# mLSTM's small matmuls over all 128 rows of the array: keys padded with zeros per head, gate parts and gate table filled up with zero rows

### Which function is being tuned?

```python
bcum = jnp.cumsum(lf, -1)
dmat = jnp.where(tri, bcum[..., :, None] - bcum[..., None, :] + ic[..., None, :], -jnp.inf)
inter = bcum + m[..., None]
mt = jnp.maximum(jnp.max(dmat, -1), inter)
s = jnp.einsum('bhtd,bhsd->bhts', qc, kc) * jnp.exp(dmat - mt[..., None])
w_inter = jnp.exp(inter - mt)
num = jnp.einsum('bhts,bhse->bhte', s, vc) + w_inter[..., None] * jnp.einsum('bhtd,bhde->bhte', qc, C)
den = jnp.sum(s, -1) + w_inter * jnp.einsum('bhtd,bhd->bht', qc, n)
...
C_new = decay[..., None, None] * C + jnp.einsum('bhs,bhsd,bhse->bhde', wk, kc, vc)
```

### What was edited?

- `ak` (two tiles of 128 rows with two heads each) becomes `akp`, a tile per head: 64 rows of keys and 64 rows of zeros. VectorE copies the keys out of PSUM in two halves of 64 rows instead of one copy of 128, and a score matmul reads all 128 rows of keys and queries.
- `pcT` keeps its other 64 rows, as zeros; `selc` is filled with zero rows from 64 to 128 on the host. The matmuls of `pe_bc` and `pe_mlstm_w` read all 128 rows.
- GpSimd writes the zeros in each layer: five more memsets, one after the other, of 64 rows by 1024 bf16.
- `qw` moves to another place in SBUF, and the scores signal once per round and not twice.

The count of matmuls and their columns stay as they are.

```diff
-    m.ak, o = carve(g, o, [128, 2, T], BF16)
+    m.akp, o = carve(g, o, [128, 4, T], BF16)
...
-    sel = g.k["selc"][0:24, 16 + (2 * dr + j) * 128:144 + (2 * dr + j) * 128]
+    sel = g.k["selc"][:, 16 + (2 * dr + j) * 128:144 + (2 * dr + j) * 128]
     if dr == 0:
-        x = pe.matmul(pb, lhsT=sel, rhs=m.pcT[0:24, CH(c)], start=True, stop=True)
+        x = pe.matmul(pb, lhsT=sel, rhs=m.pcT[:, CH(c)], start=True, stop=True)
...
-        dve.tensor_copy(out=m.ak[:, ti - 2, CH(c)], in_=g.ps[ti % 2][:]).then_inc(s["ml_ak"])
+        dve.tensor_copy(out=m.akp[0:64, 2 * (ti - 2), CH(c)], in_=g.ps[ti % 2][0:64, :])
+        dve.tensor_copy(out=m.akp[64:128, 2 * (ti - 2) + 1, CH(c)], in_=g.ps[ti % 2][64:128, :]).then_inc(s["ml_ak"])
...
+    pool.wait_ge(s["ml_mem"], 3 * l + 3)
+    pool.memset(m.pcT[64:128, :], 0.0).then_inc(s["ml_zr"])
+    for h in range(4):
+        rows = slice(64, 128) if h % 2 == 0 else slice(0, 64)
+        pool.wait_ge(s["ml_zr"], 5 * l + h + 1)
+        pool.memset(m.akp[rows, h, :], 0.0).then_inc(s["ml_zr"])
+    pool.wait_ge(s["ml_zr"], 5 * l + 5)
...
-        pe.matmul(v4(pb), lhsT=m.pcT[:, TK(i)], rhs=k["selc"][0:64, 8 + y:16:2].unsqueeze(2).to_broadcast([64, 4, 128]),
+        pe.matmul(v4(pb), lhsT=m.pcT[:, TK(i)], rhs=k["selc"][:, 8 + y:16:2].unsqueeze(2).to_broadcast([128, 4, 128]),
                   start=False, stop=False)
         for n in range(4):
-            x = pe.matmul(pb[:, TK(n)], lhsT=k["selc"][0:64, 2 * n + y:2 * n + y + 1].to_broadcast([64, 128]), rhs=m.pcT[:, TK(i)],
+            x = pe.matmul(pb[:, TK(n)], lhsT=k["selc"][:, 2 * n + y:2 * n + y + 1].to_broadcast([128, 128]), rhs=m.pcT[:, TK(i)],
                           start=False, stop=n == 3)
...
-            rows = slice(64 * y, 64 * y + 64)
-            x = pe.matmul(g.ps[2 + y][:, TK(n)], lhsT=m.ak[rows, n % 2, TK(t)], rhs=m.aqT[rows, n % 2, TK(t)], start=True, stop=True)
-            if n == 3:
-                x.then_inc(s["ml_sp"])
+            x = pe.matmul(g.ps[2 + y][:, TK(n)], lhsT=m.akp[:, 2 * (n % 2) + y, TK(t)], rhs=m.aqT[:, n % 2, TK(t)], start=True, stop=True)
+    x.then_inc(s["ml_sp"])
```

More of the change, by code:

```diff
@@ L186, in tensors @@
     for nm, shp in (("lp", [128, NL, LPW]), ("cflags", [128, 4]), ("ident", [128, 128]), ("blockones", [128, 128]),
-                    ("tri", [128, 3, 128]), ("maskb", [128, 256]), ("selc", [64, 528]), ("ropeP", [128, 128]), ("ropeCS", [128, 2, T]), ("swamask", [128, 8, 384]),
+                    ("tri", [128, 3, 128]), ("maskb", [128, 256]), ("selc", [128, 528]), ("ropeP", [128, 128]), ("ropeCS", [128, 2, T]), ("swamask", [128, 8, 384]),
                     ("gmQ", [64, T]), ("gmK", [64, 1280]), ("fw1", [33, 128]), ("fw2", [128, 128]), ("fw3", [128, NL, 256]),
@@ L273, in arena_views @@
     m.kwp, o = carve(g, o, [128, 2, 4, 192], BF16)
-    m.qw, o = carve(g, o, [128, 2, 2, T], BF16)
     assert o <= 48 * 1024
@@ L285, in arena_views @@
     m.pcT, o = carve(g, o, [128, T], BF16)
-    m.pcT = m.pcT[0:64, :]
     m.AT, o = carve(g, o, [128, 2, 4, 128], BF16)
@@ L290, in arena_views @@
     m.wkm, o = carve(g, o, [128, 8, 8])
+    m.qw, o = carve(g, o, [128, 2, 2, T], BF16)
     assert o <= 72 * 1024
@@ L347 @@
         "fl_d ld_f ld_fw fl_pe fl_a fl_w fl_zh nm_sq nm_mm nm_ln nm_rs nm_mul nm_h ff_gu ff_sg ff_a rs_ps rs_x v_own "
-        "st_o ml_mem ml_pf ml_aq ml_ak ml_gp ml_gt ml_lf ml_cum ml_x ml_pc ml_pt ml_pct ml_wkl ml_wk ml_dec ml_dc ml_wb ml_we ml_qw0 ml_qw1 "
+        "st_o ml_mem ml_zr ml_pf ml_aq ml_ak ml_gp ml_gt ml_lf ml_cum ml_x ml_pc ml_pt ml_pct ml_wkl ml_wk ml_dec ml_dc ml_wb ml_we ml_qw0 ml_qw1 "
         "ml_st ml_av ml_mf ml_em ml_es ml_sc ml_scl ml_tk ml_kt ml_sg ml_go ml_va ml_e0 ld_C0 "
@@ L430, in pool_start @@
     pool.dma_start(out=k["maskb"].rearrange("p a b -> p (a b)"), in_=g.d["maskb"]).then_inc(s["ld_kb"], 16)
-    pool.dma_start(out=k["selc"][0:64, :], in_=g.d["selc"]).then_inc(s["ld_kb"], 16)
+    pool.dma_start(out=k["selc"][:], in_=g.d["selc"]).then_inc(s["ld_kb"], 16)
 def pe_start(g):
@@ L884, in pe_mlstm_w @@
         pe.wait_ge(s["ml_pct"], l + 1)
+        pe.wait_ge(s["ml_zr"], 5 * l + 5)
     if u < 2:
@@ L893, in pe_mlstm_w @@
     pb = g.ps[u % 2 if u < 4 else 7]
-    sel = g.k["selc"][0:24, 16 + (2 * dr + j) * 128:144 + (2 * dr + j) * 128]
+    sel = g.k["selc"][:, 16 + (2 * dr + j) * 128:144 + (2 * dr + j) * 128]
     if dr == 0:
-        x = pe.matmul(pb, lhsT=sel, rhs=m.pcT[0:24, CH(c)], start=True, stop=True)
+        x = pe.matmul(pb, lhsT=sel, rhs=m.pcT[:, CH(c)], start=True, stop=True)
     else:
         for t in range(4):
-            x = pe.matmul(pb[:, TK(t)], lhsT=sel, rhs=m.pcT[0:24, TK(7 - 4 * c - t)], start=True, stop=True)
+            x = pe.matmul(pb[:, TK(t)], lhsT=sel, rhs=m.pcT[:, TK(7 - 4 * c - t)], start=True, stop=True)
     x.then_inc(s["ml_wb"])
@@ L998, in act_mlstm_proj @@
     act.wait_ge(s["ml_pt"], l + 1)
-    act.activation(out=m.pcT, in_=g.ps[6].bitcast(BF16)[0:64, :], func=AF.Copy).then_inc(s["ml_pct"])
+    act.activation(out=m.pcT[0:64, :], in_=g.ps[6].bitcast(BF16)[0:64, :], func=AF.Copy).then_inc(s["ml_pct"])
     act_mlstm_t(g, l, 6)
@@ L1346, in dve_at @@
     dve, s, m = g.nc.vector, g.s, g.m
-    dve.wait_ge(s["ml_sp"], 16 * l + 2 * i + 2)
+    dve.wait_ge(s["ml_sp"], 8 * l + i + 1)
     dve.wait_ge(s["ml_ee"], 8 * l + i + 1)
@@ L2255, in _consts @@
     c["maskb"] = np.concatenate([np.where(r_ <= t_, 0.0, NEG), np.where(r_ >= t_, 0.0, NEG)], 1).astype(np.float32)
-    r64 = np.arange(64)[:, None]
+    r64 = np.arange(128)[:, None]
     of = np.concatenate([np.arange(8), np.arange(8)] + [2 * x + (p >= 64) for x in range(4)])
```

### What does the profiler show before the change?

The page is one execution under the profiler, slowest core; times in us unless marked ns, Lnnn a source line. Parts: engine busy times, 40 slices in busy tenths (PEclk is TensorE's granted clock), DMA queues, the critical chain, the costliest instruction groups (busy, mean ns, idle before and its releaser), DMA issues.

```text
span 1816.6 us, 24951 instructions; the slowest of 8 cores (1801.1 to 1816.6 us)
## 1 busy us (share of the span) xinstructions
PE 1648.5 (91%) x8988; PEld 781.3 (43%) x8988; DVE 625.0 (34%) x953; ACT 598.8 (33%) x945; POOL 275.3 (15%) x390
## 2 busy tenths in 40 slices
PE   4799999988877989999999999998787898999997
PEld 1344444554432344444444444455442234444443
DVE  2221211446756244112122111135675524412213
ACT  1231110544556516111033111064456651511102
POOL 1101100124501040000000110013440113000000
PEclk9999999975989799999999999997698879999999
DMA  9949865521522086565448976251160209344242
GB/s 192 178 75 166 134 109 96 97 38 33 102 38 35 12 145 111 105 108 100 78 73 153 162 133 110 49 97 39 34 123 17 47 5 165 63 88 75 48 80 93
DMA packets 44513, 163.83 MB, mean 90 GB/s; under 512 B 5471, under 2 KB 14792, under 8 KB 34794
## 3 DMA queue, kind: packets, MB, share of 16 engines
q0 software_dynamic: 30656, 143.93, 45.9%
q1 hardware_dynamic: 13738, 18.30, 3.2%
HBM read 296.68 MB, written 9.45 MB: 169 GB/s over the span
## 4 chain that ended last, share of the span: by engine, by line
PE 80%; ACT 7%; issue 5%; DVE 4%; DMA 3%; POOL 1%; ACTq 0%; DVEq 0%; SPq 0%; POOLq 0%
PE pp L707 17%; PE pp L689 16%; PE pp L691 16%; PE pp L807 6%; PE pp L1847 3%; PE pp L2046 3%; ACT sb_arena L1906 2%; PE pp L2124 2%; PE pp L801 2%; PE pp L1823 2%; DMA sb_slot<-wo 2%; PE pp L1826 2%; PE pp L537 1%; ACT sb_hT L613 1%; DVE sb_f32s L642 1%
## 5 line engine op out<-in xcount | busy, mean ns | idle before, releaser
L689 PE MATMUL pp<-sb_hT,sb_slot 128*128 128x512 bf16 x1408 | 338.2, 384 | 22.3 <-ACT sb_hT L613 22.3
L691 PE MATMUL pp<-sb_hT,sb_slot 128*128 128x512 bf16 x1408 | 337.6, 383 | 0.0
L707 PE MATMUL pp<-sb_arena,sb_slot 128*128 128x512 bf16 x1408 | 306.5, 379 | 4.8 <-DVE sb_arena L742 4.8
L742 DVE TENSOR_TENSOR sb_arena<-sb_arena,pp 128x512 bf16<-128x512 f32 x176 | 120.6, 687 | 511.2 <-ACT sb_arena L728 511.2
L728 ACT ACTIVATE sb_arena<-pp 128x512 f32<-128x512 f32 x176 | 104.6, 597 | 485.6 <-PE pp L691 485.5
L689 PEld LDWEIGHTS pp<-sb_hT,sb_slot 128*128 128x128 bf16 x1408 | 135.9, 98 | 185.9 <-issue 30.4
L691 PEld LDWEIGHTS pp<-sb_hT,sb_slot 128*128 128x128 bf16 x1408 | 139.3, 99 | 171.3 <-issue 9.1
L707 PEld LDWEIGHTS pp<-sb_arena,sb_slot 128*128 128x128 bf16 x1408 | 136.8, 98 | 168.6 <-issue 5.5
L593 ACT ACTIVATE sb_sqb<-sb_xT 128x512 bf16<-128x512 f32 x112 | 64.9, 621 | 310.2 <-DVE sb_xT L667 299.4
L667 DVE SCALAR_TENSOR_TENSOR sb_xT<-pp,sb_Gcoef,sb_xT 128x512 f32<-128x512 f32 x96 | 71.2, 750 | 264.5 <-PE pp L707 232.8
L1847 PE MATMUL pp<-sb_arena 128*128 128x512 bf16 (+3 forms) x272 | 88.0, 417 | 56.6 <-ACT sb_arena L1906 56.6
(11 more groups left out here) (218 smaller groups left out, 1668.6 us busy)
## 6 DMA issues: line engine op xcount, KB each, us to landing
sb_slot<-gu POOLq DMA_DIRECT2D x44, 1024.0 KB, 9.7
sb_arena<-w_ada POOLq DMA_DIRECT2D x72, 512.0 KB, 13.1
sb_slot<-dn POOLq DMA_DIRECT2D x32, 704.0 KB, 6.9
sb_slot<-dftF POOLq DMA_DIRECT2D x8, 1024.0 KB, 13.7
sb_slot<-dftG POOLq DMA_DIRECT2D x8, 1024.0 KB, 9.3
sb_xT<-xT SPq DMA_DIRECT2D x8, 512.0 KB, 27.7
sb_slot<-win POOLq DMA_DIRECT2D x4, 1024.0 KB, 9.6
sb_slot<-wo POOLq DMA_DIRECT2D x4, 1024.0 KB, 16.6
```

Source lines behind the costliest of these rows:

```text
L689: pe.matmul(pg[:], lhsT=s3[:, k, jj * 128:(jj + 1) * 128], rhs=g.hT[:, k, CH(c)], start=k == 0, stop=k == 7)
L691: i_ = pe.matmul(pu[:], lhsT=s3[:, k, 256 + jj * 128:256 + (jj + 1) * 128], rhs=g.hT[:, k, CH(c)], start=k == 0, stop=k == 7)
L707: i_ = pe.matmul(g.ps[(o + 2) % 6][:], lhsT=s3[:, j, :], rhs=g.aT[:, j, CH(c)], start=j == 0, stop=j == NFF - 1)
L742: dve.tensor_tensor(out=g.aT[:, 2 * i + jj, CH(c)], in0=g.sg[:, u % 3, :], in1=g.ps[2 * (u % 3) + 1][:], op=ALU.mult).then_inc(s["ff_a"])
```

### How long did it take before?

| | before |
|---|---|
| time, median of 3 (lowest to highest) | 1813.69 us (1811.49 to 1816.99) |
| the profiled execution: its time, and the span of its slowest core | 1817.63 us, 1816.6 us |
| spans of the 8 cores in it | 1801.1 to 1816.6 us |
| TensorE busy, share of the span | 1648.5 us, 91% |
| VectorE, ScalarE, GpSimd busy | 34%, 33%, 15% |
| mean granted TensorE clock, by core | 0.931 to 0.939 |

### Did it help?

The kernel now needs 0.68% less time.

The changed kernel took 0.9932 of the time before (95% interval 0.9904 to 0.9960), which is 12.3 us off the 1813.69 us, about 1801.4 us; the execution profiled below took 1797.76 us. In some executions, of the kernel before as well, all four cores of a die (0 to 3, or 4 to 7) are granted a lower clock and the time is some per cent longer; these are left out of every ratio here, and a die in that state is not read from a profile.

A forecast was written before the change was run, and what follows sets the result against it. TensorE at half clock was taken to bound the loops, VectorE at full clock. Gain 12 - 3 - 2 = 7 us on the loop, some 2 us more for the slowest core: 1805 us predicted, range 1794 to 1812 us.

The forecast's parts named there:

- the rows of the array that a matmul reads count for the clock: mLSTM loop of eight rounds: matmuls filling only 24 or 64 rows keep TensorE at 0.50; full rows bring the clock back.
- A round of about 4.4 us at full clock, set by VectorE: In the loop, VectorE's 3.75 us of work at a busy share of 3.41/4 makes a round 1.2 us less than 5.62.
- Return of the clock two or three rounds into the loop: With full rows, TensorE's clock comes back that late, leaving five rounds of eight to gain in each layer.
- Five rounds of each loop: In the loops of two layers, five of eight rounds each get 1.2 us shorter, 12 us in all.
- late rounds that had the clock back before: Late in the loop the old kernel already sees the clock return, so 3 us are taken off the gain.
- The costs: Lost overlap of score matmuls in the loop, about 1 us, plus copies and memsets ahead of it, 1 us.
- The lost overlap of the score matmuls: In slow rounds the eight score matmuls may grow by 0.3 us from 0.54 us, about 1 us in all.
- The slowest core: With no clock recovery in its first layer's loop, it gains above the mean, some 2 us more.

### Why was the prediction right, and where its size was off?

**The main cause.** The gain is the granted clock of TensorE in the two mLSTM loops. Before, the clock fell while TensorE waited for GpSimd ahead of the loop, and then stayed at 0.50 (1.2 GHz) for 26 us in which TensorE was busy all the time; now it averages 0.93 over the same 26 us (both on core 7). The two loops fell from 40.46 and 40.81 us to 33.85 and 33.38 us, 14.0 of the 14.2 us that the mean core gained. It was forecast that the rows of the array that a matmul reads count for the clock; here they did even where they hold only zeros. With all of the change in place but 64 and 24 rows read again, the kernel took 1.0014 of the time before, and the clock was 0.50 over the first 26 us of both loops on every core. With full rows for the gate matmuls alone it took 0.9935, against 0.9932 with the whole change; on cores 0 to 3 its two loops gained 11.5 us, and 14.0 us with the whole change.

The Trainium skill, "TensorE: Matmul & The Clock Gate", section "What's actually happening", says that the clock is set by how busy TensorE has been of late. By busy time alone the old loop would have come back to full clock, and the change would have done nothing there; the trace differs (26.00 of 26.00 us busy at 0.50), and the rows read make the difference.

**The rival that the prediction had not seen.** Full rows also take away a gap of about 0.11 us at each change of row count. It is not what brings the gain: with four such changes a round put back, and nearly all columns on full rows, the kernel took 0.9929; with narrow rows and two of the eight changes taken out, 1.0014. In the fifth round both of these kernels have four changes, and the clock was 1.00 in all 16 loops of the one and 0.50 in 14 of 16 of the other. The gaps may still move the moment at which the clock comes back: with the four put back it came a round later in six loops of 16, and with two taken out it came early in three. Narrow rows without any change of row count were not run.

**A round of about 4.4 us at full clock, set by VectorE: right.** Rounds on core 7 took 4.16 and 4.41 us, where VectorE was busy for 4.4 of 5 us; before, they took 5.62 us.

**Return of the clock two or three rounds into the loop: too late.** It was back by the first round in all 16 loops. This is the term that was mis-sized. Five rounds of each loop were to gain 1.2 us each, and 3 us were taken off for late rounds that had the clock back before: 9 us for both layers, where 14.0 us were measured. The first three rounds, for which the clock was to be still on its way, gained 2.0, 1.5 and 1.2 us on core 7 (to 3.60, 4.16 and 4.41 us); the fourth gained 0.2, the fifth 1.4 us, and the last two 0.1 and nothing. So little was left in the late rounds, as forecast, and the early ones brought what was missing.

**The costs: 2 us charged, hardly any paid.** With the added memsets (about 0.95 us each on GpSimd) and key copies the first layer's first product came 0.2 us later on the mean core (390.87 against 390.64 us). The lost overlap of the score matmuls was priced at 0.3 us a round at half clock. At full clock the eight took 0.61 us with full rows and 0.40 us with 64, so the overlap is lost, but TensorE has idle time there: with full rows for the gate matmuls alone, and narrow scores, the kernel ran no faster.

**The slowest core: 2 us added, not seen.** It was to gain above the mean. In the timed ratio it gained 12.3 us, in one pair of executions the mean core 14.2 us. The time of the changed kernel lies 5 to 13 us above the span of its mean core in three executions, so a term of 2 us cannot be read from them.

In sum, 8.7 us off the time was forecast (1805 us, range 1794 to 1812 us), and 12.3 us were measured (about 1801.4 us). The loops gained 5 us more than forecast and the costs of 2 us were hardly paid, while the slowest core gained less than the mean core and not more. These errors offset each other in part, so that the total came this close is partly luck.

**What eats part of the gain.** At full clock TensorE waits in the loop (1.27 and 1.95 us for GpSimd in two rounds in a row on core 7), then the clock falls (0.69 from 405 to 410 us), and that round took 5.39 us. The clock fell so once in 11 of the 16 loops. That the waits bring it down is likely from their order, and was not tested.

### What carries over to other kernels?

Where a trace shows TensorE busy without a break and yet at half clock, look at how many rows its matmuls read: zero rows in operands that exist anyway can bring the clock back. A 512-column matmul takes no longer for them (0.42 us with 128 rows and 0.40 us with 64 at half clock); matmuls of 64 rows that overlap in pairs do (eight of 128 columns 0.61 against 0.40 us at full clock). So try it first on the matmuls with the most columns, which here brought 11.5 of 14.0 us of the loops by themselves. It pays as far as the next engine lets it: VectorE took over at 4.2 to 4.4 us a round.

### What did the runs show of the hardware that was not expected?

- A matmul that reads another number of rows than the one before it starts about 0.11 us late, at either clock: 0.54 against 0.42 us from one 512-column matmul to the next at half clock, 0.31 against 0.21 us at full clock. TensorE shows as busy all the while; the sign is idle time of the weight loads (0.44 us) ahead of a load that begins only with its own matmul. The Trainium skill, "TensorE: Matmul & The Clock Gate", section "Part 2: What happens when you issue a matmul", lets a weight load run ahead if row groups do not conflict or the spare weight buffer takes it; the trace agrees for 128 rows after 128 rows, where the load ran under the matmul ahead of it (load and earlier matmul both at 395.16 us), and not for 64 rows after 128 (load and its own matmul both at 405.38 us).
- Gaps at changes of row count cut both ways for the clock. Without them it was back by the first round in all 16 loops, but fell again for a round in 11 of them (on core 7 TensorE was busy for 19.14 of 26 us, the clock 0.93 on average). With four a round put back it returned a round later in six loops, and then stayed at 0.97 to 1.00 up to the sixth product in all 16 (on core 7 busy for 20.24 us, the clock 1.00). The times of the two kernels do not differ.
